# A hybrid encoder block on eight cores: a buffer for each gated product, the last row block's two quarters in one PSUM sum, and the fourth quad of convolution weights earlier

## The chip, the cores and the metric

The kernel runs on the 8 NeuronCores of one Trainium2 chip. Core c computes half of the sequence (2048 positions) of batch c // 2; the odd cores get their half reversed in time. No core waits for another. The metric is the device time in microseconds of the slowest core.

## What is computed

```python
z = rms_norm(h, g_mix);  p = z @ w_in            # 1024 -> 512 value | 512 gate | 512 ssm input
u = value * sigmoid(gate)                        # the gated products
conv_out = silu(layer_norm(depthwise_conv31(u))) # 512 channels
ssm_out  = glu(gelu(s5_both_directions(ssm_u)))  # 512 channels, 32 groups x 16, 64 complex states
h = h + concat(conv_out, ssm_out) @ w_out
h = h + square(relu(rms_norm(h) @ w_ff1)) @ w_ff2  # 1024 -> 4096 -> 1024
return rms_norm(h, g_final)[:, 16:, :]
```

## The kernel before

Each engine has a program of its own, written out by hand, and every dependence is a semaphore: `sig(name, key)` marks an instruction, `at(name, key)` waits for it. An engine runs its program in order, so what stands behind a waiting instruction waits too. SP (SyncE) issues most DMAs.

**Gate stage** (`gate_and_value`, `gated`). Twenty products v are formed. Sixteen of them are the products n = 4 b + c of the core's own columns, for quarter b of the positions and channel group c; v = 3 to 6 are small ones for the edges, and from v = 7 on n = v - 4. For each, PE (TensorE) runs 8 gate and 8 value matmuls into two banks, ACT (ScalarE) takes the sigmoid, and DVE (VectorE) multiplies into `usc[n % 2]`. PE may be two products ahead of DVE, since the banks alternate. DVE waits before product n until the DMA of product n - 2 out of that buffer has landed (`cw_out`). SP writes each product to DRAM (`c_write`), and after the fourth of a quarter it waits for the last two writes and issues two reads that bring the quarter back in another layout (`c_read`, tile `uc`). Later writes stand behind these on SP.

**Between the products** DVE runs the scan of the state space part: the generator `sc` holds 56 steps of the local scan and then 50 mixed steps, 38 of the carry and 12 that make the convolution weights of quads 0 to 2 (`cd_weights`, four instructions for each quad). `advance(sc, 6)` stands before each of the products v = 7 to 19.

**Strips** (`strip_set`). Four sets of small matmuls, each followed by two ACT copies and two small DVE adds (`strip_v`). Set 1 waits for the last product, and set p for the adds of set p - 2. After each set's adds DVE does `advance(sc, 6)`. The first convolution pair waits for the adds of set 3 and for the reads of the last quarter; SP's writes of the strips wait for the same adds.

**Convolution** (`conv_pair`, `stat_pair`). 16 pairs of groups, two pairs for each quad of weights. DVE makes quad 3 (`cd_weights(3)`), whose buffer is free after pair 1; POOL (GpSimd) makes quads 4 to 7. From the third pair on PE runs two statistics matmuls beside each pair. DVE meanwhile corrects the scan (`scan_corr`, 5 steps for each of 8 columns; 40 steps for 16 units and 40 for 4 more), and in its order quad 3 stands after 16 steps of it. Then come the S5 outputs, the layer norm, the GLU and the transfers of the mixed rows, which SP issues, then the loads of `h`, the output projection and the second norm.

**FFN.** 32 steps, step = 4 fc + b: chunk fc of 512 hidden channels, row block b of 512 rows (4 tiles of 128). PE runs `hidden(step + 1)` (32 matmuls) and then `ffn_out(step)` (8 sums of 4 matmuls, banks 4 to 7 in turn, sum n waits for DVE's add of sum n - 4). ACT takes the relu and POOL the square (`hid[step % 2]`). DVE adds each sum to `h` (L787). In the last chunk each tile t is finished after its two adds: ACT squares and sums the row (L773), DVE does the final norm of tile t - 2 (L1166, L1171), and SP writes it out. Tile 15 is done in halves. Weight chunks alternate between two buffers: chunk fc is loaded by POOL (`load_w`) once chunk fc - 2 is read.

```python
            n = 4 * b + c
            if n >= 2:
                V.wait_ge(*at("cw_out%d" % (n % 2), n - 2))
            V.tensor_tensor(usc[n % 2][:], pb[vb][:], sgts[v % 2][:], op=ALU.mult).then_inc(*sig("vgx", v))
```

## Time and profile before

| | us |
|---|---|
| median of 3 runs (909.88 to 911.04) | 911.02 |
| the profiled execution's own time | 910.17 |
| its span, the slowest core (7) | 908.9 |
| its fastest core (5) | 901.6 |
| PE busy | 775.3 (85%) |
| DVE busy | 493.2 (54%) |
| POOL busy | 396.4 (44%) |
| ACT busy | 358.4 (39%) |
| PE matmuls L515 and L532 (FFN) | 226.4 and 226.7 |

The profile is of core 7. Of the span, 64% of the chain that ended last is PE, 8% DVE, 7% ACT, 5% POOL and 4% DMA. The gate stage ends at about 263 us, the convolution runs from 275 to 324 us, the FFN from 450 us to the end. The shares are averages over stages with different limits, so each part of the change is to be read from its own stage.

### The profile page before, as it was taken

To read this page: it belongs to the slowest core of one execution; us is meant where nothing else is said; L and a number is where in the kernel's file an instruction comes from. 1 tells how busy PE (TensorE), PEld (TensorE's weight loads), DVE (VectorE), ACT (ScalarE), POOL (GpSimd) and SP (SyncE) were. 2 spreads that over 40 slices of the span, in tenths; PEclk is the share of its full clock that TensorE was granted. 3 is DMA by queue.
4 is the path that set the end of the run, shared out by engine and by line. 5 is a ranking of instruction groups with operands and counts; after the bars stand their busy time and mean duration, and the time that the engine had idled before them with its cause. 6 is when DMAs were issued, how large, how long until landed. Compare 5 with 4: busy or idle time off the path is not lost.

```text
span 908.9 us, 14623 instructions; the slowest of 8 cores (901.6 to 908.9 us)
## 1 busy us (share of the span) xinstructions
PE 775.3 (85%) x4584; PEld 385.8 (42%) x4584; DVE 493.2 (54%) x938; ACT 358.4 (39%) x590; POOL 396.4 (44%) x431
## 2 busy tenths in 40 slices
PE   1457658589878994699999999999999999999993
PEld 0233335245334573245544444444444444444441
DVE  5746875837799763446634344343343343342568
ACT  5878976533124546546631211211211112112453
POOL 3777994846899524000052423324333233323230
PEclk9988898899988997899999999999999999999997
DMA  8469985453458785697050500505013050320035
GB/s 254 131 192 239 179 165 128 101 88 45 63 82 91 73 161 157 181 268 208 1 93 1 85 9 9 85 1 93 0 25 69 1 93 1 52 42 1 35 128 209
DMA packets 64779, 87.20 MB, mean 96 GB/s; under 512 B 7584, under 2 KB 47648, under 8 KB 64704
## 3 DMA queue, kind: packets, MB, share of 16 engines
q1 hardware_dynamic: 49584, 66.18, 30.9%
q0 software_dynamic: 14400, 19.76, 13.8%
q8 instruction: 39, 0.64, 0.3%
q14 instruction: 36, 0.29, 0.2%
q10 hardware_dynamic: 720, 0.33, 0.1%
HBM read 86.56 MB, written 19.45 MB: 117 GB/s over the span
## 4 chain that ended last, share of the span: by engine, by line
PE 64%; issue 8%; DVE 8%; ACT 7%; POOL 5%; DMA 4%; SPq 3%; DVEq 0%; ACTq 0%; POOLq 0%
PE p_pb L515 24%; PE p_pb L532 23%; PE p_pb L488 5%; PE p_pb L365 3%; SPq L1483 3%; ACT s_zt L591 2%; POOL s_yv L1398 2%; PE p_pb L287 2%; PE p_pb L406 1%; ACT s_zt L596 1%; PE p_pb L416 1%; PE p_pb L417 1%; DMA scr_uc<-s_usc 1%; POOL s_cw L1280 1%; DMA s_h<-xl 1%
## 5 line engine op out<-in xcount | busy, mean ns | idle before, releaser
L787 DVE TENSOR_TENSOR s_h<-s_h,p_pb 128x512 f32<-128x512 f32 x288 | 194.7, 685 | 260.0 <-PE p_pb L532 248.1
L1280 POOL TENSOR_TENSOR s_hid<-s_rl 128x512 bf16<-128x512 f32 x128 | 132.6, 1039 | 322.0 <-ACT s_rl L756 322.0
L532 PE MATMUL p_pb<-s_w2c,s_hid 128*128 128x512 bf16 x1024 | 226.7, 379 | 3.0 <-DVE s_h L787 3.0
L515 PE MATMUL p_pb<-s_zf,s_w1c 128*128 128x512 bf16 x1024 | 226.4, 379 | 0.0
L756 ACT ACTIVATE s_rl<-p_pb 128x512 f32<-128x512 f32 x128 | 76.0, 596 | 327.4 <-PE p_pb L515 318.0
L532 PEld LDWEIGHTS p_pb<-s_w2c,s_hid 128*128 128x128 bf16 x1024 | 99.8, 98 | 124.8 <-issue 5.1
L515 PEld LDWEIGHTS p_pb<-s_zf,s_w1c 128*128 128x128 bf16 x1024 | 100.2, 98 | 120.0
L287 PE MATMUL p_pb<-s_zsl,s_winu 128*128 128x512 bf16 x256 | 69.3, 422 | 10.0 <-ACT s_ust L612 9.5
L264 PE MATMUL p_pb<-s_ident,s_zt 128*128 128x128 bf16 (+1 forms) x264 | 25.3, 253 | 45.0 <-ACT s_zt L596 36.2
L365 PE MATMUL p_pb<-s_zsl,s_winv 128*128 128x512 bf16 x256 | 58.0, 386 | 6.3 <-DVE s_usc L997 5.0
L596 ACT ACTIVATE s_zt<-s_xt,s_ss 128x1024 bf16<-128x1024 f32 (+1 forms) x33 | 38.0, 1153 | 18.9 <-POOL s_ss L1280 18.9
L287 PEld LDWEIGHTS p_pb<-s_zsl,s_winu 128*128 128x128 bf16 x256 | 25.8, 107 | 41.6 <-issue 22.3
L264 PEld LDWEIGHTS p_pb<-s_ident,s_zt 128*128 128x128 bf16 (+1 forms) x264 | 20.0, 114 | 53.2 <-issue 52.4
L365 PEld LDWEIGHTS p_pb<-s_zsl,s_winv 128*128 128x128 bf16 x256 | 24.9, 99 | 38.7 <-issue 11.2
L1280 POOL TENSOR_TENSOR s_cw<-s_ct,s_ct 128x1088 bf16<-128x1088 f32 x16 | 40.0, 2503 | 0.6
L488 PE MATMUL p_pb<-s_wout,s_mixc 128*128 128x512 bf16 x128 | 34.3, 388 | 7.0 <-DMA s_mixc<-scr_yc 7.0
L1280 POOL TENSOR_TENSOR s_ct<-s_pwre,s_cmat 128x1088 f32<-128x1088 f32 x16 | 34.5, 2157 | 2.9 <-ACT s_winu L671 1.5
L591 ACT ACTIVATE s_zt<-s_xt 128x1024 bf16<-128x1024 f32 (+1 forms) x33 | 34.5, 1047 | 1.6 <-PE p_pb L264 1.6
L1280 POOL TENSOR_TENSOR s_ct<-s_pwim,s_cmat 128x1088 f32<-128x1088 f32 x16 | 34.4, 2147 | 0.0
L488 PE MATMUL p_pb<-s_wout,s_mixs 128*128 128x512 bf16 x128 | 34.0, 389 | 0.0
L787 DVE TENSOR_TENSOR s_zf<-p_pb,s_pv 128x1024 bf16<-128x1024 bf16 x16 | 19.6, 1224 | 23.5 <-PE p_pb L497 23.5
L304 PE MATMUL p_pb<-s_ident,s_wsr 128*128 128x128 bf16 x128 | 12.6, 257 | 22.0 <-ACT s_wb L619 19.0
(195 smaller groups left out, 956.9 us busy)
## 6 DMA issues: line engine op xcount, KB each, us to landing
s_xt<-xl SPq DMA_DIRECT2D x32, 512.0 KB, 5.8
s_h<-xl SPq DMA_DIRECT2D x16, 512.0 KB, 16.8
s_w1c<-w_ff POOLq DMA_DIRECT2D x8, 1024.0 KB, 11.8
s_w2c<-w_ff POOLq DMA_DIRECT2D x8, 1024.0 KB, 11.2
out<-s_h SPq DMA_DIRECT2D x15, 512.0 KB, 2.6
s_wstv<-w_in SPq DMA_DIRECT2D x4, 1024.0 KB, 8.6
s_kf<-scr_rs SPq DMA_DIRECT2D x8, 384.0 KB, 16.6
s_wstu<-w_in SPq DMA_DIRECT2D x4, 512.0 KB, 12.4
```

The costliest lines, as they stand in the source:

```text
L264: i = T.transpose(pbv[:, k * 128:k * 128 + nr], ZT[n % 2][:nr, k * 128:(k + 1) * 128], ident[:nr, :nr])
L287: mm = T.matmul(pb[i % 2][:], winu[:, k, c * 128:(c + 1) * 128], zrhs(kind, b, k), start=(k == 0), stop=(k == 7))
L365: mm = T.matmul(pb[VGB[v][half]][:, 0:n], winv[:, k, (1 - half) * 512 + c * 128:(1 - half) * 512 + (c + 1) * 128], zrhs(kind, b, k), start ...
L488: mm = T.matmul(pb[OPB[t % 3][half]][:, :], src[:, k % 4, t * 128:(t + 1) * 128], wout[:, k, half * 512:(half + 1) * 512], start=(k == 0), ...
L515: mm = T.matmul(pb[(2 + f) % 4][:, :], w1c[fc % 2][:, k, f * 128:(f + 1) * 128], zf[:, k, b * 512:(b + 1) * 512], start=(k == 0), stop=(k ...
L532: mm = T.matmul(pb[4 + n % 4][:, :], hid[step % 2][:, f, ti * 128:(ti + 1) * 128], w2c[fc % 2][:, f, half * 512:(half + 1) * 512], start=( ...
L591: A.activation(ZT[n % 2][:nr, :], XT[n % 4][:nr, :], AF.Square, scale=1.0 / 32.0, accum_out=ss[n % 4][:nr, 0:1]).then_inc(*sig("sq", n))
L596: A.activation(ZT[n % 2][:nr, :], XT[n % 4][:nr, :], AF.Identity, scale=ss[n % 4][:nr, 1:2]).then_inc(*sig("z", n))
L756: A.activation(rl[f % 2][:], pb[(2 + f) % 4][:, :], AF.Relu).then_inc(*sig("relu", (step, f)))
L787: return V.tensor_tensor(o, a, b, op=op)
L1280: return G.tensor_tensor(o, a, b, op=op)
L1483: S.dma_start(out=dst[16 * gl:16 * gl + 16, c, :].rearrange("p (t k) -> p t k", t=8), in_=bass.AP(scr[name], c * 128 * 2048 + gl * 256, [[ ...
```

## The change

1. `usc` gets 16 buffers in place of 2. The first four products use the two old ones, the other twelve lie in the space of the normalized rows `zsl` of quarters that are done. Only products 2 and 3 still wait for a write.
2. During the strips DVE advances the scan by 2 steps after each set in place of 6; what is left runs after the strips.
3. Quad 3 of the weights stands after 8 steps of the correction in place of 16.
4. The FFN's order: chunks 6 and 7 are run for row blocks 0 to 2 first, and row block 3 of both is last, as steps 30 and 31. These two share one PSUM sum: of the first four sums the chunk 6 half is accumulated while the last hidden part is still being squared, the other halves follow; the other four sums are 8 matmuls each. DVE has 8 adds less (248 in place of 256).

```diff
-    usc = [sb("usc%d" % i, [128, 512], BF16, SG + 2048 + 1024 * i) for i in range(2)]
+    usc = [sb("usc%d" % i, [128, 512], BF16, SG + 2048 + 1024 * (i % 2) if i < 4 else ZS + 16384 + 1024 * (i - 4)) for i in range(16)]
...
+    FF = [(fc, b) for fc in range(6) for b in range(4)] + [(fc, b) for fc in (6, 7) for b in range(3)] + [(6, 3), (7, 3)]
+    LASTOF = {fc: max(i for i, x in enumerate(FF) if x[0] == fc) for fc in range(8)}
+    OUTS = [(step, ti, half) for step in range(32) if step != 30 for ti in range(4) for half in range(2)]
...
+        def ffn_out_last():
+
+            T.wait_ge(*at("hid", (30, 3)))
+            for n in range(240, 244):
+                out_bank(n)
+                out_part(n, 30, True, False)
+            T.wait_ge(*at("hid", (31, 3)))
+            for n in range(240, 248):
+                if n >= 244:
+                    out_bank(n)
+                    out_part(n, 30, True, False)
+                out_part(n, 31, False, True)
...
-        for step in range(32):
-            if step + 1 < 32:
-                for f in range(4):
-                    hidden(step + 1, f)
+        for step in range(30):
+            for f in range(4):
+                hidden(step + 1, f)
             ffn_out(step)
+        for f in range(4):
+            hidden(31, f)
+        ffn_out_last()
...
-            if n >= 2:
+            if n in (2, 3):
                 V.wait_ge(*at("cw_out%d" % (n % 2), n - 2))
-            V.tensor_tensor(usc[n % 2][:], pb[vb][:], sgts[v % 2][:], op=ALU.mult).then_inc(*sig("vgx", v))
+            V.tensor_tensor(usc[n][:], pb[vb][:], sgts[v % 2][:], op=ALU.mult).then_inc(*sig("vgx", v))
...
-            advance(sc, 6)
+            advance(sc, 2)
         advance(sc, 1000)
...
-        advance(co, 16)
+        advance(co, 8)
         advance(cd_weights(3), 5)
...
             if fc >= 2:
-                G.wait_ge(*at("o_mm", 32 * (fc - 1) - 1))
+                G.wait_ge(*at("o_mm", ON[LASTOF[fc - 2], 3, 1]))
```

`out_part(n, step, first, last)` is four matmuls of sum n, `out_bank(n)` is PE's wait for the add of sum n - 4. The tile of a step is everywhere taken from the table `FF`, and sums are numbered by `OUTS`.

## Rows read from the trace of the kernel before

**Rows 1.** The cores, span and mean granted clock: the slowest and the fastest.
```profile
core 5: 901.6 us, clock 0.959
...
core 7: 908.9 us, clock 0.955
```
**Rows 2.** Windows, the FFN stretch: busy time by engine, clock, DMA share, GB/s.
```profile
450.30:879.40 429.10, 429.10 (x2001) 195.01 (x2000) 176.98 (x259) 90.14 (x156) 141.03 (x139) 1.00 0.24 42
```
**Rows 3.** Timeline of the gate stage (start us, us, what, idle before), and landings of the products' writes.
```profile
242.20 10.01 SPq L1466 DMA_DIRECT2D scr_uc<-s_usc  x4
...
248.72 0.69 DVE L997 TENSOR_TENSOR s_usc<-p_pb,s_sgt 128x512 bf16<-128x512 f32 x1 [4.86 <-DMA scr_uc<-s_usc]
...
249.55 13.97 PE L365 MATMUL p_pb<-s_zsl,s_winv 128*128 128x512 bf16 x64 [1.50 <-DVE s_usc L997]
...
DMA to landing us min/median/max: 1.7/2.9/6.4
```
**Rows 4.** Timeline, DVE: the last product, and the last step before the correction.
```profile
264.25 0.67 DVE L997 TENSOR_TENSOR s_usc<-p_pb,s_sgt 128x512 bf16<-128x512 f32 x1
...
279.26 0.46 DVE L1214 TENSOR_TENSOR s_cx<-s_cx,p_pb 128x160 f32<-128x160 f32 x1
```
**Rows 5.** Timeline: the last quarter's reads and the first convolution pair; the reads' landings.
```profile
266.80 0.85 SPq L1440 DMA_DIRECT2D s_uc<-scr_uc  x2
...
275.30 4.80 PE L406 MATMUL p_pb<-s_uc,s_cd 128*128 128x256 bf16 x30 [4.87 <-DVE s_rs L787]
...
DMA to landing us min/median/max: 4.5/5.5/6.6
```
**Rows 6.** Timeline: eighth correction step, quad 3 of the weights, and pair 6 of the convolution.
```profile
283.92 0.68 DVE L1268 TENSOR_TENSOR s_vo<-s_vo,p_pb 128x512 f32<-128x512 f32 x1
...
289.01 3.00 DVE L787 TENSOR_TENSOR s_cd<-s_cwx,p_pb 128x640 bf16<-128x640 bf16 x4
...
292.16 1.26 PE L406 MATMUL p_pb<-s_uc,s_cd 128*128 128x256 bf16 x10 [1.90 <-DVE s_cd L787]
```
**Rows 7.** Timeline: POOL's quads and its loads, and DVE's first step of the layer norm.
```profile
285.42 9.79 POOL L1280 TENSOR_TENSOR s_cd<-s_cwx,s_maskb 128x640 bf16<-128x640 bf16 x8
...
316.09 0.97 POOL L1393 DMA_DIRECT2D s_wout<-w_out  x1 [9.16 <-DVE s_st L1273]
...
324.48 0.42 DVE L787 TENSOR_TENSOR s_mean<-s_mean,p_pb 128x256 f32<-128x256 f32 x1 [9.01 <-ACT s_mean L720]
```
**Rows 8.** Tile kf, the eight reads issued from 281 us on: landings.
```profile
DMA to landing us min/median/max: 6.1/16.6/22.5
```
**Rows 9.** Core 5: first convolution pair and the FFN's first kind of matmul; core 7's.
```profile
271.16 5.10 PE L406 MATMUL p_pb<-s_uc,s_cd 128*128 128x256 bf16 x26 [5.88 <-DVE s_rs L787]
...
L515 PE MATMUL p_pb<-s_zf,s_w1c x1024: 379/379/379, 442.8 to 871.7; 128*128 128x512 bf16 x171
...
L515 PE MATMUL p_pb<-s_zf,s_w1c x1024: 379/379/379, 450.1 to 879.0; 128*128 128x512 bf16 x171
```
**Rows 10.** Timeline of the tail.
```profile
878.47 4.03 POOL L1280 TENSOR_TENSOR s_hid<-s_rl 128x512 bf16<-128x512 f32 x4 [10.95 <-ACT s_rl L756]
...
879.24 7.07 PE L532 MATMUL p_pb<-s_w2c,s_hid 128*128 128x512 bf16 x32
...
880.44 0.69 DVE L787 TENSOR_TENSOR s_h<-s_h,p_pb 128x512 f32<-128x512 f32 x1 [2.83 <-PE p_pb L532]
...
882.17 1.41 DVE L1171 SCALAR_TENSOR_TENSOR s_h<-s_h,s_ss,s_gfin 128x1024 f32<-128x1024 f32 x1
...
886.98 1.89 PE L532 MATMUL p_pb<-s_w2c,s_hid 128*128 128x512 bf16 x8 [0.67 <-DVE s_h L787]
...
899.44 1.28 DVE L787 TENSOR_TENSOR s_h<-s_h,p_pb 128x512 f32<-128x512 f32 x2
```
**Rows 11.** Loads of the last weight chunk (timeline, POOL), and the chain at step 26's hidden part.
```profile
790.18 0.75 POOL L1356 DMA_DIRECT2D s_w2c<-w_ff  x1 [4.65 <-PE p_pb L532]
...
817.24 6.91 PE p_pb L515 x32
```

More of the change, by code:

```diff
@@ L500, in hidden @@
         def hidden(step, f):
-            fc, b = step // 4, step % 4
+            fc, b = FF[step]
             if b == 0 and f == 0:
@@ L517, in hidden, with out_bank, out_part @@
             mm.then_inc(*sig("h_mm", (step, f)))
+        def out_bank(n):
+            if n >= 4:
+                T.wait_ge(*at("acc", n - 4))
+        def out_part(n, step, first, last):
+            fc = FF[step][0]
+            ti, half = OUTS[n][1:]
+            for f in range(4):
+                mm = T.matmul(pb[4 + n % 4][:, :], hid[step % 2][:, f, ti * 128:(ti + 1) * 128], w2c[fc % 2][:, f, half * 512:(half + 1) * 512],
+                              start=first and f == 0, stop=last and f == 3)
+            if last:
+                mm.then_inc(*sig("o_mm", n))
         def ffn_out(step):
-            fc, b = step // 4, step % 4
+            fc, b = FF[step]
             if b == 0:
@@ L525, in ffn_out @@
                 for half in range(2):
-                    n = 8 * step + 2 * ti + half
+                    n = ON[step, ti, half]
                     if n == 0:
                         T.wait_ge(*at("zf", 15))
-                    if n >= 4:
-                        T.wait_ge(*at("acc", n - 4))
-                    for f in range(4):
-                        mm = T.matmul(pb[4 + n % 4][:, :], hid[step % 2][:, f, ti * 128:(ti + 1) * 128], w2c[fc % 2][:, f, half * 512:(half + 1) * 512],
-                                      start=(f == 0), stop=(f == 3))
-                    mm.then_inc(*sig("o_mm", n))
+                    out_bank(n)
+                    out_part(n, step, True, True)
+        def ffn_out_last():
[6 more added lines that the diff above has]
+                if n >= 244:
+                    out_bank(n)
+                    out_part(n, 30, True, False)
+                out_part(n, 31, False, True)
         WB_AT = {7: (0,), 8: (1, 2), 9: (3,), 11: (4,), 12: (5, 6), 17: (7,), 19: (8, 9), 20: (10,), 21: (11,), 23: (12, 13), 24: (14,)}
@@ L763, in scalar_program @@
                     relu(step + 1, f)
-            if step < 28:
+            fc, b = FF[step]
+            if fc < 7:
                 continue
             for ti in range(4):
-                t = 4 * (step - 28) + ti
+                t = 4 * b + ti
                 s4 = ss[t % 4]
@@ L1175, in final_norm @@
                 V.scalar_tensor_tensor(h[:, t, cs], h[:, t, cs], s4[:, 2:3], gfin[:, cs], op0=ALU.mult, op1=ALU.mult).then_inc(*sig("fin", (t, half)))
-        for n in range(256):
-            step, ti, half = n // 8, n % 8 // 2, n % 2
-            t = 4 * (step % 4) + ti
+        before = {}
+        for n, (step, ti, half) in enumerate(OUTS):
+            fc, b = FF[step]
+            t = 4 * b + ti
             V.wait_ge(*at("o_mm", n))
-            if step >= 4:
-                V.wait_ge(*at("acc", n - 32))
-            elif n < 32:
+            if (t, half) in before:
+                V.wait_ge(*at("acc", before[t, half]))
+            else:
                 V.wait_ge(*at("h_rstd", 15))
+            before[t, half] = n
             sl = h[:, t, half * 512:(half + 1) * 512]
             tt(sl, sl, pb[4 + n % 4][:, :], ALU.add).then_inc(*sig("acc", n))
-            if step >= 28 and half == 1:
+            if fc == 7 and half == 1:
                 if t == 15:
@@ L1406, in squared @@
             if f == 0 and step >= 2:
[L1407 removed]
+                G.wait_ge(*at("o_mm", ON[step - 2, 3, 1]))
             tt(hid[step % 2][:, f, :], rl[f % 2][:], rl[f % 2][:], ALU.mult).then_inc(*sig("hid", (step, f)))
@@ L1412, in gpsimd_program @@
         for step in range(32):
-            if step % 4 == 0 and step // 4 + 1 < 8:
-                load_w(step // 4 + 1)
+            if FF[step][1] == 0 and FF[step][0] + 1 < 8:
+                load_w(FF[step][0] + 1)
             if step + 1 < 32:
```

12 lines of the change are left out of this document (6 added, 6 removed).

## The prediction

> **What bounds the kernel now.** I read the cores first: core 7 is the slowest, 908.9 us, core 5 is done at 901.6 [rows 1]. Then the windows: in the FFN stretch PE is busy for all of its 429.1 us at a granted clock of 1.00, the 2.4 GHz level [rows 2], so nothing is to be had there; a step is 64 matmuls and 13.8 us, which makes 0.216 us a matmul. What is left are the places where PE waits. The timeline shows three that the change touches. In the gate stage DVE idles 4.86 us for a write of `usc`, and PE then idles 1.50 us [rows 3]. From the last product to the first convolution pair PE has little to do for some 12 us, and pair 6 then waits 1.90 us for quad 3 of the weights [rows 5, 6]. In the tail DVE needs 2.65 us for a tile (two adds and a final norm), against 8 matmuls of PE, 1.73 us; from 886.98 on PE idles before each tile, and DVE's last adds start only at 899.44 [rows 10].
>
> **The tail (part 4).** Before, 8 tiles in a row end in the last two steps. DVE starts at 880.44 and its eighth pair of adds ends at 899.44 + 1.28 = 900.72 [rows 10]. The end of the last hidden part, 879.4, is the same point in the new order, since as many matmuls stand before it. Then the new order: 16 matmuls of the chunk 6 halves, 879.4 to 882.85; 16 matmuls that end sums 240 to 243, one each 0.86 us, to 886.3; four sums of 8 matmuls, 1.73 us each, to 893.2. DVE now has four tiles, not eight. Its adds of 240 and 241 end at 885.45, the next pair starts with the final norm between at 886.95, sum 244 at 889.6, 245 at 890.3, 246 at 892.4 and 247 when PE has ended it, 893.4 to 894.1. So the DVE queue just catches up with PE, and the last add ends at 894.1 in place of 900.7: **6.6 us**. Of this 3.0 us are PE's four idles (0.67 us and three of 0.77; the first stands in [rows 10]), and 3.6 us are DVE's backlog behind PE. What follows the last add (square, sum, the norms of tiles 13 to 15, the writes) is unchanged in kind and order. The 8 adds saved cost nothing and save nothing elsewhere.
>
> PE's new wait is `hid` (31, 3), and behind it stand all the closing matmuls. POOL's four squares end at 878.47 + 4.03 = 882.50 [rows 10]; the first halves cover until 882.85. So the wait is free with 0.2 to 0.3 us to spare; before it had 7 us of cover. If the cover is missed, the miss goes to the end one to one until DVE's share of the tile hides it; bounds 0 to 1.3 us, I take 0. A row bears on it: the final norm at 882.17, which runs beside POOL's squares, took 1.41 us [rows 10], and those without POOL beside them 1.28 us. The Trainium skill ("SBUF — State Buffer", Who interferes with whom) says that a VectorE instruction with two SBUF inputs contends with a GpSimd instruction that reads SBUF; by that rule a norm that fell upon a square would hold it. The trace agrees as far as the 0.13 us go. In the new order the norms of the step before end at 877.6, ahead of the first square, so no overlap is due.
>
> The last chunk's weights are now wanted one step sooner: its first hidden part stands where the chain has the one at 817.24, not at 831. POOL's second load of that chunk is issued at 790.18 [rows 11] and is wanted only at 838; the page gives 11 to 12 us to landing. Both are there with 15 us or more to spare, so this costs 0.
>
> **The gate stage (part 1).** PE's four last products take 13.97 us [rows 3], 3.49 each. Without the wait of product n = 10, DVE takes it when PE has its value, at 244.7 in place of 248.72. PE then doesn't idle: it begins the last four at 248.05 and ends at 262.0. DVE left alone would reach the last product 4.0 us sooner, 260.2, so PE is what it waits for: the last product starts at 262.2 in place of 264.25 [rows 4]. **2.0 us** for all that follows on DVE. SP's writes issue as before, each behind its product.
>
> **The strips (part 2).** DVE's work from the last product to the correction is the same: 264.92 to 279.72, 14.8 us [rows 4]. Two steps in place of six after each set take 16 steps of about 0.45 us from ahead of the first pair and put them behind it. DVE may now have to wait for the copies of the strips: PE's and ACT's part of a set is 0.6 and 1.05 us, against 1 to 1.6 us for two steps; bounds 0 and 2.5 us, I take 0.6, since only the first set comes before DVE has anything to do. The correction starts at 262.85 + 14.8 + 0.6 = 278.3, in place of 279.8. The strips' adds are through at about 268.5. The first pair then waits for the reads: from the end of the last product to the reads it was 1.9 us, so they are issued at 264.8, 0.45 us apart, and land 4.5 to 6.6 us later [rows 5]: with the median, 270.7 in place of 275.30. With a write of 6.4 us [rows 3] and a read of 6.6 us it is 276.4.
>
> **Quad 3 (part 3).** Pair 6 without its wait would come 14.96 us after pair 0 [rows 5, 6], at 285.7. Quad 3 is ready after 8 steps of the correction, 4.9 us (279.72 to 284.60), and its four instructions, 3.0 us [rows 6]: 278.3 + 4.9 + 3.15 = 286.3. DVE's wait for pair 1 ahead of quad 3 (behind it stands the whole correction) is met at 273.2, ten microseconds early. So pair 6 starts at 286.3 in place of 292.16, **5.85 us** sooner. 2.0 of it are the gate stage's, 4.35 the eight steps moved, -0.6 the strips. Part 2 gives none of it itself, but without it pair 0 would start near 273.3 and pair 6 at 288.2.
>
> What is late next: POOL's quads 4 and 5 start at 285.42 as before and are 9.79 us of work [rows 7]; quad 4 is ready at 290.3, pair 8 comes at 292.0. Quads 6 and 7 follow at 300 and 305, wanted at 303 and 309. The convolution thus ends 5.85 us sooner, at 318. DVE's correction ends 1.4 us sooner, at 314.1; it had 9.01 us of idle time there [rows 7] and keeps 4.5. The chain from there to the FFN (layer norm, SP's transfers, loads of `h`) holds no wait for anything but this. Core 5 shows that a lead is passed on: its pair 0 was 4.1 us ahead of core 7's and its FFN 7.3 us [rows 9].
>
> **Sum.** 6.6 + 5.85 = 12.45 us from core 7. Cores that waited less gain less in the middle, but start ahead. 910.17 - 12.45 = 897.7. The profiled execution lies 0.85 us below the median of the runs, so the median to expect is 898.5.
>
> **Rivals.**
> - *The last quarter's reads are late.* Pair 0 at 276.4, the far bound above, makes pair 6 291.4: 5 us of the middle are gone, 903.5. For it: reads and writes share the DMA engines, which made the one write 6.4 us. Against: before the last quarter's write nothing is in flight. 10%, around 901.5.
> - *The tail gives less.* A square held by a norm, or ACT's relu behind a late row sum, closes the 0.2 us of cover. Price up to one norm, 1.3 us, and with it DVE's queue moves as well: 900. By the rule of the Trainium skill named above this is where it would show. 12%.
> - *The middle's lead is lost downstream.* The loads of `wout` and the GLU weights start when the correction is done, 316.09 [rows 7], only 1.4 us sooner, and would now lie beside more of the S5 transfers. If those set the pace, the middle gives 1.4 in place of 5.85: 903. Against: SP sits waiting for ACT there. 11%.
> - *The wait for the buffer wasn't the point.* If DVE meets the missing value of PE at once in each product, the 2.0 us of the gate stage fail: 900.5. 4%.
> - *Slower.* The eight reads at 281 us took up to 22.5 us to land [rows 8]. If the last quarter's reads, with the strips' writes now right behind them, landed like that, pair 0 would start at 287.7, the wait for pair 1 would stop DVE ahead of quad 3 and of the whole correction, and pair 6 would come at 302.7, 16.4 us after my time: 915. It decides from 22 us to landing on; the slowest of these reads so far had 6.6. 3%.
>
> **How the numbers follow.** My forecast has 60%: 898.5, by itself from 896.5 to 901. The low end is a strip phase without DVE waits and a core 7 that shares DRAM better, the high end 2 us lost along the chain. With the rivals at 900 to 903 the range of 8 in 10 is 895.8 to 902.8; past it lie the far ends of the reads' and the downstream rival and the slower one. 0.2%, 1.8 us, is about what a measurement of this kernel can tell from no change. Faster 0.95, within it 0.02, slower 0.03.
>
> **What would show it.** In the profile after: no DVE idle time released by the DMA of `usc` past product 3, and the last product near 262.2; pair 0 near 270.7, with the reads as its releaser; pair 6 near 286.3, still just behind DVE's quad 3; the FFN's first matmul near 444.5; after the last hidden part 64 matmuls without a gap of more than 0.3 us, the last add 0.9 us behind PE's end, and a span near 896.5. Wrong would be a PE wait for `hid` in the tail, pair 0 past 275, or a POOL quad as the releaser of pair 8 or later.

## The result, and the profile after

The changed kernel takes 900.89 us (median of 4 runs, 900.71 to 903.01), the kernel before, beside it, 910.45 us. The ratio is 0.9897 with a 95% interval of 0.9883 to 0.9911, so the change gives 9.4 us, at least 8.1 and at most 10.7. The forecast was 12.45 us and 898.5, with a range of 895.8 to 902.8. Line numbers below are those of the changed kernel: gate matmuls L370, strips L390, convolution L411, its statistics L421 and L422, S5 products L440, hidden L520, output part L533, the products on DVE L1028.

The head of the page of the changed kernel.

```profile
span 899.3 us, 14510 instructions; the slowest of 8 cores (890.8 to 899.3 us)
```

The span is 9.6 us shorter than the 908.9 of [rows 1]. Now core 2 is the slowest, and before it was core 7. The grouped rows by line give the first and the last start of each kind of matmul, and these cut a core's span into stages. First core 7 of the kernel before:

```profile
L365 PE MATMUL p_pb<-s_zsl,s_winv x256: 376/379/634, 188.5 to 263.1; 128*128 128x512 bf16 x128
...
L435 PE MATMUL p_pb<-s_uo,s_kf x32: 269/310/310, 323.8 to 348.2; 128*128 128x256 bf16 x32
```

The third row of this kind, for the hidden matmuls, stands in [rows 9]. Then core 2 of the changed kernel:

```profile
L370 PE MATMUL p_pb<-s_zsl,s_winv x250: 376/379/631, 189.0 to 262.0; 128*128 128x512 bf16 x125
...
L440 PE MATMUL p_pb<-s_uo,s_kf x32: 269/310/310, 320.8 to 345.2; 128*128 128x256 bf16 x32
...
L520 PE MATMUL p_pb<-s_zf,s_w1c x1002: 379/379/379, 447.1 to 876.0; 128*128 128x512 bf16 x167
```

With the last product between them (264.25 in [rows 4], 262.58 below) the slowest core reads:

| stage of the slowest core | before | after | gain | forecast |
|---|---|---|---|---|
| up to the first gate matmul | 188.5 | 189.0 | -0.5 | 0 |
| to the last product | 75.8 | 73.6 | 2.2 | 2.0 |
| to the first S5 product matmul, the end of the convolution | 59.5 | 58.2 | 1.3 | 3.85 |
| to the first hidden matmul | 126.3 | 126.3 | 0 | 0 |
| the hidden matmuls | 428.9 | 428.9 | 0 | 0 |
| from the last hidden matmul's start to the end | 29.9 | 23.3 | 6.6 | 6.6 |
| span | 908.9 | 899.3 | 9.6 | 12.45 |

The table sets two different cores side by side. On the mean of the eight cores the gate stage gives 1.4 us, the convolution's stage 2.2, the tail 6.6, and the stage ahead of the FFN loses 0.1; the mean span goes from 905.2 to 895.1 us.

**The gate stage.** The timeline of the changed kernel, core 2, DVE's products and PE's matmuls:

```profile
238.07 24.33 PE L370 MATMUL p_pb<-s_zsl,s_winv 128*128 128x512 bf16 x109 [0.16 <-DVE s_usc L1028]
...
262.58 0.69 DVE L1028 TENSOR_TENSOR s_usc<-p_pb,s_sgt 128x512 bf16<-128x512 f32 x1 [0.26 <-PE p_pb L370]
```

DVE's 4.86 us of idle time behind a write of `usc`, and PE's 1.50 behind DVE [rows 3], are gone. PE runs from 238.07 to 262.4 without a gap, and DVE now waits for PE.

**The middle.** Of the chain of what ended last the last write and the later read, under them the timeline of the same core, and then the landings of the two reads:

```profile
263.35 1.78 DMA scr_uc<-s_usc
265.57 6.68 DMA s_uc<-scr_uc
```
```profile
265.20 0.85 SPq L1473 DMA_DIRECT2D s_uc<-scr_uc  x2
...
272.82 6.34 PE L411 MATMUL p_pb<-s_uc,s_cd 128*128 128x256 bf16 x30 [6.55 <-DMA s_uc<-scr_uc]
...
278.19 0.69 DVE L1296 TENSOR_TENSOR p_pb<-s_cx,p_pb 128x512 f32<-128x512 f32 x1
...
282.84 3.01 DVE L818 TENSOR_TENSOR s_cd<-s_cwx,p_pb 128x640 bf16<-128x640 bf16 x4
...
289.17 1.26 PE L411 MATMUL p_pb<-s_uc,s_cd 128*128 128x256 bf16 x10
```
```profile
DMA to landing us min/median/max: 4.8/5.7/6.7
```

Pair 0 is released by the reads, as forecast, but at 272.8 and not at 270.7. Quad 3 is ready at 285.85, earlier than the 286.3 of the forecast, and pair 6, at 289.17, has no wait before it. The 30 matmuls of the first pairs took 6.34 us; on core 7 before they took 4.80 [rows 5]. The windows of core 2, before, in and behind the wait (PE, PEld, DVE, ACT, POOL busy, then the granted clock):

```profile
263.00:266.20 3.20, 1.83 (x96) 1.13 (x96) 2.42 (x10) 2.99 (x6) 2.98 (x5) 1.00 0.14 44
266.30:272.80 6.50, 0.00 (x0) 0.01 (x1) 5.94 (x17) 1.38 (x5) 6.21 (x8) 0.67 1.13 154
272.82:279.10 6.28, 6.28 (x31) 4.40 (x32) 5.97 (x13) 2.94 (x6) 5.71 (x10) 0.52 0.77 92
279.10:290.00 10.90, 10.90 (x55) 6.28 (x54) 10.38 (x19) 5.87 (x12) 10.47 (x14) 1.00 1.15 111
```

PE does nothing for 6.5 us, the granted clock goes from 1.00 (the 2.4 GHz level) to a mean of 0.67, and the first pairs run at 0.52, nearly all at the 1.2 GHz level. The Trainium skill ("TensorE: Matmul & The Clock Gate", What's actually happening) says that the throttled state is the default and that activity releases it. These rows agree: the clock falls in an idle stretch and is back after some microseconds of work. On three of the eight cores (2, 5 and 7) the 30 matmuls took 6.21 to 6.35 us, and there the stage is 57.9 to 58.2 us; on the other five they took 4.8 to 5.04, and it is 56.3 to 56.6. The clock fell on those five as well. What differs is when it came back. The windows of core 4, where pair 0 starts at 271.0, and then of core 7 of the kernel before, where it starts at 275.3:

```profile
267.00:271.00 4.00, 0.00 (x0) 0.02 (x1) 3.69 (x9) 0.00 (x0) 3.71 (x6) 0.50 1.16 160
271.00:273.70 2.70, 2.69 (x13) 1.88 (x14) 2.70 (x6) 0.24 (x1) 2.41 (x4) 0.50 0.20 25
273.80:278.00 4.20, 4.20 (x28) 2.80 (x27) 3.89 (x9) 3.84 (x9) 3.91 (x7) 1.00 0.96 110
```
```profile
275.30:277.90 2.60, 2.60 (x13) 1.80 (x14) 2.50 (x7) 0.15 (x1) 2.31 (x4) 0.50 0.57 77
```

On core 4 the first 2.7 us of pair 0 and what follows run at 0.50, on core 2 the first 6.0 us. Over the eight cores the clock is back 2.8 to 3.3 us behind the start of pair 0, or 5.7 to 6.0 us. In the kernel before it fell on all eight too: the 4.80 us of core 7 are the short case there, and on cores 0, 2 and 6 the 30 matmuls took 5.95 us.

**The tail.** Timeline of the changed kernel, core 2:

```profile
875.62 4.03 POOL L1313 TENSOR_TENSOR s_hid<-s_rl 128x512 bf16<-128x512 f32 x4 [9.91 <-ACT s_rl L786]
...
876.25 14.06 PE L533 MATMUL p_pb<-s_w2c,s_hid 128*128 128x512 bf16 x63
...
880.99 0.69 DVE L818 TENSOR_TENSOR s_h<-s_h,p_pb 128x512 f32<-128x512 f32 x1 [6.23 <-PE p_pb L533]
...
890.49 0.69 DVE L818 TENSOR_TENSOR s_h<-s_h,p_pb 128x512 f32<-128x512 f32 x1 [0.57 <-PE p_pb L533]
...
892.10 0.16 DVE L818 TENSOR_TENSOR s_ss<-s_ss 128x1 f32<-128x1 f32 x1 [0.92 <-ACT s_sq L809]
```

PE has no gap to the end (before it waited for DVE from 886.98 on [rows 10]), and DVE's last add ends 0.87 us after PE's end (0.9 forecast). POOL's squares end at 879.65, no norm beside them. DVE's wait of 0.92 us ahead of the norm of tile 13 was there before as well (0.93 us on core 7), so it is no part of the gain. One of the experiments takes it away.

### The profile page after: what moved, and what is told of

Same layout as the page of the kernel before. It is cut to its first block, busy times and chain, and to the rows that moved or that the text cites. A ratio compares the mean times of both kernels' runs of the same rounds, so it can differ in the third digit from the quotient of the medians.

```text
span 899.3 us, 14510 instructions; the slowest of 8 cores (890.8 to 899.3 us)
## 1 busy us (share of the span) xinstructions
PE 771.9 (86%) x4515; PEld 387.2 (43%) x4584; DVE 489.0 (54%) x930; ACT 358.6 (40%) x590; POOL 396.1 (44%) x431
## 4 chain that ended last, share of the span: by engine, by line
PE 68%; issue 8%; ACT 6%; POOL 5%; DMA 5%; DVE 4%; SPq 3%; ACTq 0%; DVEq 0%; POOLq 0%
PE p_pb L520 24%; PE p_pb L533 24%; PE p_pb L493 5%; PE p_pb L370 5%; SPq L1516 3%; DMA s_xt<-xl 2%; PE p_pb L411 2%; PE p_pb L292 2%; POOL s_yv L1431 2%; ACT s_zt L621 2%; PE p_pb L421 2%; PE p_pb L422 2%; POOL s_ct L1313 1%; POOL s_cw L1313 1%; DMA s_h<-xl 1%
## 5 line engine op out<-in xcount | busy, mean ns | idle before, releaser
L818 DVE TENSOR_TENSOR s_h<-s_h,p_pb 128x512 f32<-128x512 f32 x280 | 189.8, 686 | 258.5 <-PE p_pb L533 246.6
L520 PE MATMUL p_pb<-s_zf,s_w1c 128*128 128x512 bf16 x1002 | 224.9, 379 | 1.2
L533 PE MATMUL p_pb<-s_w2c,s_hid 128*128 128x512 bf16 x1005 | 225.0, 379 | 1.0
L786 ACT ACTIVATE s_rl<-p_pb 128x512 f32<-128x512 f32 x128 | 75.9, 596 | 316.9 <-PE p_pb L520 306.2
L533 PEld LDWEIGHTS p_pb<-s_w2c,s_hid 128*128 128x128 bf16 x1024 | 100.2, 98 | 120.9 <-issue 0.6
L520 PEld LDWEIGHTS p_pb<-s_zf,s_w1c 128*128 128x128 bf16 x1024 | 100.0, 98 | 120.2
L292 PE MATMUL p_pb<-s_zsl,s_winu 128*128 128x512 bf16 x243 | 66.8, 421 | 12.0 <-ACT s_ust L642 8.9
L370 PE MATMUL p_pb<-s_zsl,s_winv 128*128 128x512 bf16 x250 | 57.5, 387 | 5.3 <-DVE s_usc L1028 3.5
L370 PEld LDWEIGHTS p_pb<-s_zsl,s_winv 128*128 128x128 bf16 x256 | 25.0, 99 | 37.2 <-issue 9.7
L818 DVE TENSOR_TENSOR s_zf<-p_pb,s_pv 128x1024 bf16<-128x1024 bf16 x16 | 19.6, 1225 | 23.4 <-PE p_pb L502 23.4
```

Of the source, the lines that this page charges most:

```text
L292: mm = T.matmul(pb[i % 2][:], winu[:, k, c * 128:(c + 1) * 128], zrhs(kind, b, k), start=(k == 0), stop=(k == 7))
L370: mm = T.matmul(pb[VGB[v][half]][:, 0:n], winv[:, k, (1 - half) * 512 + c * 128:(1 - half) * 512 + (c + 1) * 128], zrhs(kind, b, k), start ...
L520: mm = T.matmul(pb[(2 + f) % 4][:, :], w1c[fc % 2][:, k, f * 128:(f + 1) * 128], zf[:, k, b * 512:(b + 1) * 512], start=(k == 0), stop=(k ...
L533: mm = T.matmul(pb[4 + n % 4][:, :], hid[step % 2][:, f, ti * 128:(ti + 1) * 128], w2c[fc % 2][:, f, half * 512:(half + 1) * 512], start=f ...
L786: A.activation(rl[f % 2][:], pb[(2 + f) % 4][:, :], AF.Relu).then_inc(*sig("relu", (step, f)))
L818: return V.tensor_tensor(o, a, b, op=op)
```

## The experiments

Two views are used for all of them: the stage table above, made for each core, and the timeline at the place in question. Two stretches matter: from the last product to the first S5 product matmul (L440), called the middle here, and from the start of the last hidden matmul to the end, called the tail. Where an expectation of a later run says that the middle ends at the output projection, it means the same point, L440. Every ratio is to the kernel before, which ran beside them. The middle over the eight cores of each run, from these rows:

| run | mean | least | most |
|---|---|---|---|
| kernel before | 59.2 | 58.2 | 59.9 |
| changed kernel, first and second profile | 57.0, 57.7 | 56.3, 56.5 | 58.2, 58.4 |
| tail alone | 59.0 | 58.5 | 59.9 |
| two buffers | 56.9 | 56.3 | 58.0 |
| six steps | 58.8 | 58.6 | 59.1 |
| quad 3 late | 59.6 | 59.6 | 59.7 |
| reads in parts | 55.7 | 55.1 | 56.5 |
| 12 unused matmuls | 57.6 | 56.4 | 58.5 |
| 26 unused matmuls | 55.6 | 55.2 | 56.0 |
| reads in parts, quad 3 after 3 steps, norm first | 56.4 | 54.7 | 57.7 |

### Parts 1 to 3 undone, the tail alone

```diff
-    usc = [... SG + 2048 + 1024 * (i % 2) if i < 4 else ZS + 16384 + 1024 * (i - 4)) for i in range(16)]
+    usc = [... SG + 2048 + 1024 * i) for i in range(2)]
...
-            advance(sc, 2)
+            advance(sc, 6)
...
-        advance(co, 8)
+        advance(co, 16)
```

The wait for the write and the buffer's index are those of the kernel before again.

> The changed kernel with parts 1 to 3 undone: two buffers for the products, 6 steps after each strip set, quad 3 after 16 steps; only the FFN's new order is left. Theory (the tail gives 6.6 us on every core, because it starts from each core's own last hidden part): 6.5 us faster than before, 903.9, ratio 0.9928; from the start of the 64 closing matmuls to the last add 14.9 us as in the changed kernel, against 21.5 before. Rival (the tail gives less on the slowest core and the middle more): 3 to 5 us, 0.995.

Measured: 904.21 us, ratio 0.9927 (0.9914 to 0.9940). The tail is 23.3 to 23.4 us on all cores, where it was 29.9. PE's last stretch, its slowest core:

```profile
880.60 14.05 PE L533 MATMUL p_pb<-s_w2c,s_hid 128*128 128x512 bf16 x64
```

By the ratio that is 6.7 us, and the forecast of this term was 6.6. The tail is separate from the rest: it adds to whatever stands ahead of it, on every core.

### Part 1 undone: two buffers for the products

```diff
...
-            if n in (2, 3):
+            if n >= 2:
                 V.wait_ge(*at("cw_out%d" % (n % 2), n - 2))
-            V.tensor_tensor(usc[n][:], ...
+            V.tensor_tensor(usc[n % 2][:], ...
...
```

> The changed kernel with part 1 undone (two buffers, products wait for the write two before). Theory (everything up to the first pair hangs on the last product, by its write and the reads behind it): DVE idles 4.9 us again on the late core of a pair, the last product comes 2.0 us later, and so do the reads, pair 0 and the end: 2.0 us slower than the changed kernel, 902.9, ratio 0.992. Rival (DVE had the time to spare, what bounds pair 0 is the strips): 0 to 0.5 us slower.

Measured: 902.18 us, ratio 0.9921 (0.9896 to 0.9946). The timeline of the slowest core, 5:

```profile
248.09 0.69 DVE L1028 TENSOR_TENSOR s_usc<-p_pb,s_sgt 128x512 bf16<-128x512 f32 x1 [4.91 <-DMA scr_uc<-s_usc]
...
248.93 3.40 PE L370 MATMUL p_pb<-s_zsl,s_winv 128*128 128x512 bf16 x15 [1.55 <-DVE s_usc L1028]
```

Both waits of [rows 3] are back, 4.91 for 4.86 us and 1.55 for 1.50. From the first gate matmul to the last product it is 75.8 or 75.9 us on cores 0, 3 and 5, 74.9 on core 4, and 72.2 to 73.6 on the others. So the wait belongs to some cores only, and part 1 is worth 2.2 us where it is. By the ratios it is 2.2 us too, though the intervals overlap. The rival that DVE would meet PE's missing value anyway is out.

### Part 2 undone: six steps behind each set of strips

```diff
-            advance(sc, 2)
+            advance(sc, 6)
```

> The changed kernel with part 2 undone (6 steps of the scan after each strip set). Theory (pair 0 is bound by the landing of the last quarter's reads, 10.2 us after the start of the last product): the strips' adds end about 10.1 to 10.8 us after the last product starts, so pair 0 comes 0 to 0.7 us later, and the time is the same within 0.7 us, ratio 0.990. Rival (the strips bind pair 0, as the prediction's 4.6 us for it assume): 3 to 4 us slower, 904.5, ratio 0.9935.

Measured: 904.07 us, ratio 0.9914 (0.9897 to 0.9931). Core 0, the slowest:

```profile
272.47 5.54 PE L411 MATMUL p_pb<-s_uc,s_cd 128*128 128x256 bf16 x30 [5.74 <-DVE s_rs L818]
```

Pair 0 is again released by the strips' adds, 11.1 to 11.6 us behind the last product, against 9.8 to 10.2. That costs 1.5 us by the ratios (1.1 or 1.8 by the mean of the middle, against the second or the first profile of the changed kernel), between the theory's 0 to 0.7 and the rival's 3 to 4. In the middle, part 3 without part 2 gives 0.4 us on the mean.

### Part 3 undone: quad 3 after 16 steps of the correction

```diff
-        advance(co, 8)
+        advance(co, 16)
```

> The changed kernel with part 3 undone (quad 3 after 16 steps of the correction). Theory (on the late cores pair 6 comes 16.4 us after pair 0 and leaves quad 3 3.3 us to spare): quad 3 ready 4.35 us later makes pair 6 wait 1.1 us, 1.1 us slower than the changed kernel, 902.0, ratio 0.991. Rival (quad 3 still sets pair 6, as predicted): 4.35 us slower, 905.2, ratio 0.9945.

Measured: 904.26 us, ratio 0.9931 (0.9912 to 0.9950). Core 1, one where the clock was back early, 2.9 us behind the start of pair 0:

```profile
289.53 1.26 PE L411 MATMUL p_pb<-s_uc,s_cd 128*128 128x256 bf16 x10 [3.38 <-DVE s_cd L818]
```

Pair 6 waits 2.75 to 3.4 us on the cores whose first 30 matmuls took 4.8 us (1, 3, 5) and 1.1 to 1.6 on the rest, where they took 6.0 to 6.4, and the middle is the same on all of them (59.6 to 59.7): a clock that is back later costs nothing here, as it only shortens the wait. The theory's 1.1 us holds for the cores that it was made for, and by the mean of the middle part 3 is worth 1.9 to 2.6 us; the rival's 4.35 isn't reached. By the ratios it is 3.1 us, where the two intervals all but touch (from 0.9912, and up to 0.9911). Part 2 without part 3 gives nothing of the middle, part 3 without part 2 gives 0.4, and both together 1.5 to 2.2. Pair 6 starts at the later of two times, that of the reads' path (pair 0 and PE's work) and that of DVE's path (the correction's first steps and quad 3). Part 2 pulls in the first and part 3 the second, and the gain of each is seen only with the other in.

### The last quarter's reads in eight parts

```diff
...
+        def c_read_part(c):
+            S.wait_ge(*at("cw_out%d" % (c % 2), 12 + c))
+            for sx in (6, 7):
+                S.dma_start(out=uc[16 * sx:16 * sx + 16, 8 * c:8 * c + 8, 2:258], ...).then_inc(*sig("ul_in%d" % c, None, 16))
...
+            if i % 4 == 0:
+                T.wait_ge(*at("ul_in%d" % (i // 4)))
...
```

The two reads of all four channel groups become eight of one group each, issued as each group's product is written, and conv pair 0 waits for the first group only.

> The changed kernel with the last quarter's two reads cut into eight, two for each group of 8 channel groups, each pair issued as soon as its product's write has landed; pair 0 then needs only the first two. Theory (the reads' landing binds pair 0 and with it the middle): pair 0 no longer waits for a read but for the strips' adds, 5.5 us after the start of the last product in place of 10; pair 6 then waits for quad 3 and comes 23.5 us after the last product, in place of 24.8 on cores with a warm clock and 26.6 on those with a cold one: 1.2 to 3 us faster than the changed kernel, 898.7, ratio 0.9875. Rival (the middle's lead is lost downstream, in the transfers ahead of the FFN): the same time, 0.9897, and a longer way from the S5 part to the FFN.

Measured: 899.02 us, ratio 0.9885 (0.9870 to 0.9900). Core 0, PE's timeline, and the landings of the parts:

```profile
265.49 5.10 PE L413 MATMUL p_pb<-s_uc,s_cd 128*128 128x256 bf16 x30 [2.02 <-ACT s_uc L668]
...
283.44 1.26 PE L413 MATMUL p_pb<-s_uc,s_cd 128*128 128x256 bf16 x10 [2.69 <-DVE s_cd L820]
```
```profile
DMA to landing us min/median/max: 2.3/2.4/2.9
```

Pair 0 comes 5.7 us behind the last product, 4.1 to 4.5 us sooner than in the changed kernel, and is no longer released by a read but by ACT's copy of the edge columns into `uc`. The middle is 55.1 to 55.2 us on five cores: 1.2 of the 4.4 us stay, and most of the rest is pair 6's wait for quad 3, 2.5 to 2.7 us, DVE's path again. On cores 1, 4 and 6 the middle is 56.5. The windows of core 1, in that wait and behind it:

```profile
282.40:285.00 2.60, 0.01 (x1) 0.04 (x2) 2.60 (x5) 0.00 (x0) 2.46 (x4) 0.89 1.16 107
285.00:289.10 4.10, 4.10 (x14) 2.30 (x15) 3.79 (x9) 1.47 (x3) 4.10 (x5) 0.65 1.15 104
```

Even this idle time of 2.6 us was enough for the lower clock on three cores, and it cost them 1.4 us; on the other five, with the same idle time, it stayed at 1.00.

### Twelve unused matmuls in the wait before pair 0

```diff
+        T.wait_ge(*at("strip_a", (2, 1)))
+        T.wait_ge(*at("strip_v", (2, 1)))
+        for x in range(12):
+            T.matmul(pb[2][:], ident[:], bbf[:, 0:512], start=True, stop=True)
         for i in range(16):
             conv_pair(i)
```

> The changed kernel with twelve matmuls of 512 columns more between the strips and pair 0, which write a free bank and are not used. Theory (the first three pairs take 6.3 us instead of 4.9 where PE's clock fell while it waited for the reads): the 30 first matmuls take 4.8 to 5.0 us on all cores, and cores that were cold win 1.4 us, the others nothing: 0.5 to 1.4 us faster than the changed kernel, 900, ratio 0.989. Rival (what makes them slow is the data's arrival or ACT, not the clock): no change in the 6.3 us.

Measured: 900.67 us, ratio 0.9903 (0.9889 to 0.9916). Core 3, timeline and windows:

```profile
265.22 2.75 PE L590 MATMUL p_pb<-s_bbf,s_ident 128*128 128x512 bf16 x12 [0.51 <-DVE s_rs L822]
271.92 6.04 PE L411 MATMUL p_pb<-s_uc,s_cd 128*128 128x256 bf16 x30 [3.95 <-DMA s_uc<-scr_uc]
```
```profile
268.00:271.90 3.90, 0.00 (x0) 0.01 (x1) 3.59 (x9) 0.00 (x0) 3.61 (x6) 0.82 1.07 163
271.90:278.00 6.10, 6.08 (x31) 4.45 (x32) 5.79 (x14) 2.93 (x6) 5.67 (x9) 0.56 0.69 82
```

The expectation failed: on five cores the 30 matmuls still took 6.0 to 6.35 us, and on the other three 4.8 to 5.0, the same two cases as without the filler. It only made the clock fall later: it was at 0.50 from 0.2 to 1.4 us ahead of pair 0 on all eight cores. This run doesn't tell whether the idle time is the cause and 3.1 to 3.9 us of it are still too many, or whether it is something else.

### Twenty-six of them

```diff
-        for x in range(12):
+        for x in range(26):
```

> As filler, but with 26 unused 512-column matmuls ahead of pair 0 instead of 12. The 12 left PE idle for 3.1 to 3.9 us, and on five of eight cores the granted clock still fell (0.56 of full in the stretch of pair 0's 30 matmuls on core 3). 26 of them at 0.215 us are 5.6 us, which leaves PE idle under 1.5 us. First theory: the idle time is what lets the clock fall; then the 30 matmuls take 4.8 to 5.0 us on every core, the window before and after stays at a granted clock of 1.00, and the cores that took 6.2 gain 1.3 us: from the last product to the output projection 56.4 on all; ratio about 0.989. Rival: the clock falls for another cause (the strips' small matmuls ahead of the gap): the 30 matmuls take 6.2 to 6.35 us on most cores as before, and the time is that of the changed kernel. Where the filler outlasts the reads, pair 0 comes later by what is over, up to 0.3 us.

Measured: 899.62 us, ratio 0.9877 (0.9861 to 0.9892); the changed kernel in the same minutes 902.24. Core 7, the slowest, timeline and windows:

```profile
266.31 5.77 PE L590 MATMUL p_pb<-s_bbf,s_ident 128*128 128x512 bf16 x26 [0.51 <-DVE s_rs L822]
272.51 3.76 PE L411 MATMUL p_pb<-s_uc,s_cd 128*128 128x256 bf16 x30 [0.43 <-issue]
```
```profile
265.90:272.00 6.10, 5.69 (x26) 2.48 (x26) 5.59 (x16) 1.34 (x4) 5.81 (x8) 1.00 1.15 147
272.00:278.00 6.00, 5.42 (x37) 3.71 (x37) 5.69 (x13) 3.80 (x9) 5.43 (x9) 1.00 0.48 73
```

The clock stays at 1.00 throughout, here and on the other seven cores, and the 30 matmuls take 3.76 us, less than the 4.8 of the best core without a filler. Those too had run a part at the lower level. Pair 6 starts at 286.29, 24.2 us behind the last product. The idle time is what lets the clock fall: the strips' small matmuls stand ahead of the filler as before, so the rival is out. Filling it gives 2.1 us of the middle on the mean (57.7 to 55.6), 2.6 by the medians, for matmuls that compute nothing.

### The norm of tile 13 ahead of DVE's last wait

```diff
                 if t == 15:
+                    final_norm(13)
                     s4 = ss[t % 4]
                     V.wait_ge(*at("h_sq", ("f", 15, 1)))
...
-                if t >= 2:
+                if 2 <= t < 15:
                     final_norm(t - 2)
```

> The changed kernel with the final norm of tile 13 ahead of DVE's wait for the squares of tile 15. Theory (in the tail DVE idles 0.92 us there and everything behind it is DVE work): the norm of 1.4 us covers the wait, 0.9 us faster than the changed kernel, 900.0, ratio 0.9887; from the last hidden part to the end 22.4 us in place of 23.3. Rival (the writes of the last tiles set the end): nothing.

Measured: 898.45 us, ratio 0.9888 (0.9872 to 0.9903). Core 2:

```profile
888.70 1.28 DVE L1202 SCALAR_TENSOR_TENSOR s_h<-s_h,s_ss,s_gfin 128x1024 f32<-128x1024 f32 x1
889.90 0.15 DVE L818 TENSOR_TENSOR s_ss<-s_ss 128x1 f32<-128x1 f32 x1
```

The wait of 0.92 us is gone, and the tail is 22.2 to 22.4 us in place of 23.3. The term is certain by the stage (the same on all cores); by the ratios alone, 0.9888 against 0.9897, it couldn't be told.

### The cover taken away in the tail

```diff
-            T.wait_ge(*at("hid", (30, 3)))
+            T.wait_ge(*at("hid", (31, 3)))
             for n in range(240, 244):
```

> The changed kernel with PE waiting for the last square before the chunk 6 halves of sums 240 to 243 and not behind them. Theory (these 16 matmuls are the cover of that wait, and DVE follows PE within 1 us): PE idles 3.2 us after the last hidden part, the last add comes 3.2 us later, 3.2 us slower than the changed kernel, 904.1, ratio 0.9933. Rival (DVE's queue, 2.65 us a tile, sets the tail and has that time to spare): under 1 us slower.

Measured: 906.44 us, ratio 0.9969 (0.9958 to 0.9979). The tail is 28.3 to 28.6 us on seven cores and 29.7 on core 3. Core 3, timeline and windows:

```profile
879.90 16.79 PE L533 MATMUL p_pb<-s_w2c,s_hid 128*128 128x512 bf16 x64 [3.48 <-POOL s_hid L1313]
```
```profile
876.40:879.90 3.50, 0.03 (x1) 0.03 (x1) 0.00 (x0) 1.19 (x2) 3.25 (x4) 0.84 0.15 61
879.90:885.70 5.80, 5.80 (x14) 2.02 (x15) 0.00 (x0) 0.00 (x0) 0.00 (x0) 0.51 0.00 0
```

The expectation of some 3 us more fell short: the idle time is 3.48 us, but the tail is 5.0 to 5.3 us longer on most cores and 6.4 on this one. The remainder is the matmuls: 64 of them took 16.79 us here and 14.05 above, 14 of them at the granted clock of 0.51.

### The same, with the wait filled

```diff
             T.wait_ge(*at("hid", (30, 3)))
+            out_bank(240)
+            for x in range(14):
+                T.matmul(pb[4][:, :], hid[30 % 2][:, 0, 0:128], w2c[FF[30][0] % 2][:, 0, 0:512], start=True, stop=True)
+            T.wait_ge(*at("hid", (31, 3)))
             for n in range(240, 244):
```

The edit is shown against the changed kernel.

> As no_cover (PE waits for the last row block's fourth hidden tile before it starts on the half sums of chunk 6), with 14 unused 512-column matmuls in that wait. In no_cover PE was idle for 3.48 us on core 3, the granted clock was 0.51 of full in the 5.8 us behind that, and 64 matmuls took 16.79 us where 63 took 14.06 in the changed kernel; from the last group of hidden matmuls to the end 28.5 us, 5.2 more than with the cover: 3.3 of idle time and some 2.3 of slower clock by this reading. First theory: 14 matmuls are 3.0 us and leave 0.5 idle, the clock stays at 1.00, and the last group to the end takes 23.3 + 3.3 = 26.6 less what overlaps, so 26.0 to 26.6; 2 us less than no_cover, ratio about 0.995. Rival: the clock is lowered by something else in the tail (the end of the weight loads, a quieter DVE): 28.5 again.

Measured: 905.40 us, ratio 0.9941 (0.9928 to 0.9955). The tail is 26.8 to 27.0 us on all cores, and on the slowest, 6:

```profile
877.06 3.19 PE L556 MATMUL p_pb<-s_w2c,s_hid 128*128 128x512 bf16 x14
880.70 13.97 PE L533 MATMUL p_pb<-s_w2c,s_hid 128*128 128x512 bf16 x64 [0.45 <-POOL s_hid L1317]
```

With the wait as long as before but PE busy in it, the 64 matmuls take 13.97 us. So of what the missing cover costs, 3.6 us are the wait and 1.6 (2.8 on core 3) are the clock that falls in it. It is the second place, and another kind of work, where filling PE's idle time holds the clock.

### Reads in parts, quad 3 after three steps, and the norm first

The edits of the reads in parts and of the norm, and:

```diff
-        advance(co, 8)
+        advance(co, 3)
```

> A version put together from what the earlier runs showed: the last quarter's reads in parts, the norm of tile 13 ahead of DVE's wait for the last tile's squares, and the fourth quad of convolution weights after three steps of the correction instead of eight. In quarter_in_parts pair 6 waited 2.5 to 2.7 us for that quad, and on cores 1, 4 and 6 the ten matmuls after the wait took 2.29 us instead of 1.26. First theory: with the quad 3 us sooner pair 6 comes 15.1 us after pair 0 with no wait; the whole correction still ends at the same time, since the same instructions stand ahead of its end. From the last product to the output projection 52.6 to 53 us (55.2 to 56.6 in quarter_in_parts, 56.4 to 58.2 in the changed kernel); from the last group of hidden matmuls to the end 22.3. Time: 899.0 - 2.6 - 1.0 = 895.4, ratio about 0.985. Rival: the stages behind the convolution are bound by the correction's end or by POOL, not by PE, so the 2.6 us of pair 6 return as a wait for one of them before the output projection: 55.2 again, ratio 0.9875.

Measured: 900.27 us, ratio 0.9887 (0.9873 to 0.9900), in the minutes in which the changed kernel took 902.24. Core 7, the slowest, the timelines of PE and of POOL:

```profile
284.18 1.26 PE L413 MATMUL p_pb<-s_uc,s_cd 128*128 128x256 bf16 x10
...
289.25 1.26 PE L413 MATMUL p_pb<-s_uc,s_cd 128*128 128x256 bf16 x10 [2.09 <-POOL s_cd L1316]
```
```profile
284.19 15.88 POOL L1316 TENSOR_TENSOR s_cd<-s_cwx,s_maskb 128x640 bf16<-128x640 bf16 x13
```

Pair 6 has no wait any more: it comes 20.8 us behind the last product, where it was 23.6 with the reads in parts alone. The lead is lost at pair 8, which now waits 2.1 to 3.3 us for POOL's quad 4, and behind it the two statistics pairs run at the lower clock again on seven of the eight cores; on core 6, where the clock stayed at 1.00, the middle is 54.7. POOL has no idle time ahead of that: it does its own share of the scan's correction up to 284.2. So the rival of this run was right in kind, with POOL as the place. The norm kept its 1.1 us (tail 22.2 to 22.4). Of all these versions the shortest time against the kernel before is the one with 26 unused matmuls, 0.9877; in the same minutes its interval ends at 0.9892 and that of the changed kernel begins at 0.9894, and with the changed kernel's first interval (from 0.9883) it overlaps, so a better version is likely and only just shown.

### The changed kernel once more

Nothing is edited.

> The changed kernel once more, beside the three others on the same chip, so that they have it in the same minutes: 0.9897 of the kernel before, 0.9883 to 0.9911.

Measured: 902.24 us (902.00 to 902.50), ratio 0.9908 (0.9894 to 0.9921), within the interval of the first result. Its slowest core, again 2, had 73.4, 58.4 and 130.0 us in the stages up to the last product, the S5 products and the FFN, and a tail of 23.3. The 130.0 is the only one out of line with the table above (126.3).

On the mean of the eight cores that stage is 126.9 us here, 125.4 in the first profile of the changed kernel and 125.3 in the kernel before. The difference lies in the S5 products, where the granted clock was lower. The windows of core 7 in the second part of the S5 products, in this profile and then in the first:

```profile
329.00:344.20 15.20, 15.20 (x176) 12.88 (x174) 14.35 (x25) 4.22 (x9) 14.05 (x27) 0.81 0.64 183
```
```profile
327.00:340.00 13.00, 13.00 (x178) 11.13 (x176) 13.00 (x23) 4.25 (x9) 11.85 (x23) 1.00 0.49 156
```

The first and the last start of the S5 products (L440) lie 25.3 to 26.9 us apart on the eight cores (26.0 on the mean), and 24.4 or 24.5 in the first profile and in the kernel before. What is left of the stage is 100.9 us on the mean in both profiles of the changed kernel and 100.8 in the kernel before. The granted clock of 0.81, which is neither of the two levels, stands in this stage in all four profiles of this set, on every core, and in none of the others. Why it was granted isn't shown, and no profile of the kernel before was taken in those minutes.

## Why the forecast was right in sign and place, and 2.85 us too high

**The tail: right.** 6.6 us forecast, 6.6 in the stage table, on every core, and 6.7 in the run with the tail alone. The cover, 0.2 to 0.3 us, held. The price of a missed cover was put at the miss "one to one"; the run without cover shows that it is more, since the clock falls in the gap: 5.2 us for a wait of 3.5. The norms were forecast to end ahead of POOL's squares, and did. So the rival with a norm that holds a square (12%) was out, and the rule of the Trainium skill that it was weighed with ("SBUF — State Buffer", Who interferes with whom) found nothing to act on here. The row that the forecast weighed it by says little: the norm of 1.41 us began at 882.17 and the squares ended at 882.50, so the two overlapped for 0.33 us.

**The gate stage: right.** Forecast 2.0, measured 2.2 on the slowest core. The run with two buffers brings the same two waits back. The rival of 4% is out.

**The middle: right in its mechanism, mis-sized.** The forecast had pair 6 at 24.1 us behind the last product (286.3 - 262.2), and it came 26.6 behind it (289.17 - 262.58). The 5.85 us of the forecast are the difference of the two times; the three parts that it names for them, 2.0, 4.35 and -0.6, add up to 5.75. Two terms are wrong:
- *"With the median, 270.7".* Pair 0 waits for both reads, so the slower of the two binds, not the median of both. The reads were issued 2.6 us behind the last product, as forecast; the later one landed 6.7 us after its issue, itself 0.4 us behind the first, and PE started 0.57 us after that. On all eight cores the later read took 6.3 to 6.7 us, and the far bound of the forecast's own row was 6.6. Pair 0 came 10.2 us behind the last product instead of 8.5: 1.7 us, of which 1.2 are the landing and the rest the step to PE, which the forecast had left out.
- *"Pair 6 without its wait would come 14.96 us after pair 0".* It came 16.35 us after it: 1.4 us. The number was taken from core 7 [rows 5, 6], where the clock was back 2.7 us behind the start of pair 0; on core 2 of the changed kernel it was back after 6.0 us. Before, cores 0, 2 and 6 had needed 5.95 us for the same 30 matmuls against core 7's 4.80, and core 5 in [rows 9] 5.10 for 26 of them: the forecast took the short case and didn't price the long one. On five cores of the changed kernel pair 6 did come 14.8 to 15.1 us after pair 0. That the slowest core was one of the other three is chance as far as the runs show.

Of these 3.1 us the 0.6 by which quad 3 was to bind are covered, and 2.5 remain, which is the stage's shortfall (3.85 - 1.3). That quad 3 would be "still just behind" pair 6 failed with it: it was ready 3.3 us early. The rival with late reads (10%) is the first term at its small end. Its place was right, its size, 5 us, was not.

**The rest.** The first gate matmul of the slowest core was 0.5 us later, and the gate stage gave 0.2 more: 2.55 + 0.5 - 0.2 = 2.85. The stage from the S5 products to the FFN was 126.3 us in both, and 125.3 and 125.4 on the mean of the cores; in the second measurement all that it has more lies in the S5 products, at the granted clock of 0.81. So the lead isn't lost downstream (11%). The run with the tail alone and the one with the reads in parts say the same: their S5 products begin at 321.6 and 316.5 us on the mean, and the stage behind is 125.9 and 125.5. POOL's quads 4 and 5 were to be ready in time, and were. The slower rival (3%) had no ground: PE's wait for the reads was at most 7.07 us in any run.

Not settled are why the clock is back early on some cores and late on others behind the same wait, and why it was granted at 0.81 in the S5 products of the last four profiles.

## What to carry to other kernels

When several transfers release an instruction, cost it with the slowest of them and add the step from the landing to the engine, and where PE waits for some microseconds, price the work behind it at the lower clock, with a short and a long case taken from several cores, or fill the wait with unused matmuls. Two paths that meet at one instruction are to be written down side by side before an edit is costed: shortening one gives only up to the other, and shortening both ends at a third, which here was POOL. A read that lies on the path is best cut so that the first consumer waits only for its own part.

## What the runs showed of the hardware that I had not expected

- **How long the clock stays low behind a wait differs from core to core.** With 6.05 to 7.07 us of idle time ahead of pair 0 it fell to 0.50 on all sixteen cores of the two profiles of the changed kernel. Where it was back 2.8 to 3.5 us behind the start of pair 0 (five cores in one profile, two in the other), the 30 matmuls took 4.8 to 5.2 us; where it took 5.3 to 6.0 us (three and six), they took 6.0 to 6.35. With 3.1 to 3.95 us of idle time it was five of eight. With 2.02 us (the reads in parts) the clock was back after 3.4 to 3.7 us and they took 5.1 on all, and with 0.43 us it stayed at 1.00 and they took 3.76. Ahead of pair 6, with 2.5 to 2.7 us, it fell on three cores of eight. Such a cost is best entered as two values with a chance each.
- **A granted clock of 0.81 stood in one set of runs and in no other.** Of fourteen profiles the four of the last set have it, for 7.7 to 27 us on each core, between the start of the S5 products and the FFN. With it the S5 products took 1.5 us longer on the mean (26.0 for 24.5), while the FFN behind it ran at 1.00 there too.
- **Smaller reads land far sooner.** Two reads of 256 KB each, in rows of 512 bytes, landed after 4.8 and 6.7 us; eight of 64 KB after 2.3 to 2.9 on core 0, and after 4.0 at most on any. The last of them was in 5.8 us behind the last product, where the later large one was in after 9.7. They were also issued further apart, and no run tells the size from the spacing. The Trainium skill ("DMA: Bandwidth & Descriptors", Anatomy of one DMA — SWDGE (gpsimd) path) gives, for a DMA that GpSimd issues, a fixed cost of some 2.0 us and the bytes at 436 GB/s. Carried over to these reads, which SP issues, that is an estimate of 2.15 us for a part and of 3.2 us for the two large reads together. The parts are near it, and the large reads are not: here the measured 6.7 decides.
